# Six of nine key-value pairs of a fused attention and feed-forward layer are moved into the first batches of attention

## The chip, the cores and the metric

The kernel runs on all 8 cores of one Trainium2 chip. Each core computes one batch element by itself and the cores exchange nothing. The metric is the device time in microseconds of the slowest core. All times below are of one profiled execution, on its slowest core (core 3), unless they are called a median.

## The reference

One layer, with DEPTH = 1, on 2048 latent tokens and 256 context tokens of width 1024. The input is RMS-normed and modulated with a shift and a scale that come from the condition vector. One projection gives queries (16 heads of 64), keys and values (4 heads), Fourier channels and gate logits.

```python
h_c = modulate(rms_norm(ctx, g_norm_mix), csh_m, csc_m)
kc, vc = split(h_c @ w_in[:, Q_W:V_END])          # context: keys, values only
h_x = modulate(rms_norm(x, g_norm_mix), sh_m, sc_m)
qx, kx, vx, fx, glx = split_in_proj(h_x @ w_in)
qx, kx = apply_rope(rms_norm(qx, g_q)), apply_rope(rms_norm(kx, g_k))
attn_x = blocked_attention(qx, concat([kc, kx]), concat([vc, vx]))
mix_x = merge_branches(attn_x, fx, glx, ...)      # gates, DFT branch, projections
x = x + gt_m * mix_x
x = x + gt_f * swiglu(modulate(rms_norm(x, g_norm_ffn), sh_f, sc_f), w_gate_up, w_down)
return rms_norm(x, g_final)
```

## The kernel before

Each of the five engines runs its own written-out list of instructions, and semaphores tie the lists together. Tokens are worked on in 18 tiles of 128 rows: 16 latent and 2 context. Two tiles make a pair, so there are 9 pairs (NKP). The work goes in this order.

**Norms and transposes.** SyncE loads the tiles of x (`load_x`) into ten slots. ScalarE squares each tile and makes the reciprocal root of the mean (`square_x`, `rstd_x`), VectorE scales the tile (`norm_x`), TensorE transposes it (`turn_first`) and VectorE copies the result to hT or hcT (`first_copy`). Before the change this is done for all 18 tiles ahead of anything else.

**Modulation.** GpSimd starts four loads of w_ada (ADA_FIRST) once the tile that ADA_AFTER names is there, tile 9, with w_kv ahead of the fourth, and then the first half of w_q. TensorE turns each block of w_ada into columns (`ada_cols`), VectorE makes the scale and shift out of them, and then hT is modulated in place: block 0 (four tiles) by VectorE (`modulate`), block 1 by ScalarE, blocks 2 and 3 and the context by GpSimd, all three engines at once.

**Keys, values and first queries.** For each pair, `kv` makes keys (16 matmuls of 256 columns in one bank) and values (16 more in another). VectorE and ScalarE norm and rotate the keys (`k_heads`, `k_add`, `k_scale`, `rstd_k`), TensorE transposes them (`turn_k`) and ScalarE copies them to kT. Four groups of queries (`q_mm`, `first_heads`, `first_rotate`, `turn_q`) are made between pairs 4 to 7. All 9 pairs are done before attention.

**Attention.** There are 32 units of 18 steps. A step is a score (`qk`, two matmuls of 512 columns), an exponential on ScalarE (1024 columns) and the products (`av`). Two steps make a batch, so there are 288 batches (NB). `plan()` writes out by hand which piece of other work stands in each batch's slot on TensorE: the remaining queries (q, qt), the Fourier projection (f), the late columns and rows of w_ada (ac, ar), the transforms (ch, gx, px, pq, pp) and three quarters of the mixing with its gates (m0 to m3). A piece of size 2 takes the slots of two batches. In the plan before, batches 0 to 283 each hold one such unit and batches 284 to 287 hold none. The loads that these pieces need are issued by GpSimd, and most wait for an earlier piece to be done:

```python
for i in range(8):
    late.setdefault(0 if i == 0 else END["ac", i - 1] + 1 if i <= 4 else END["ar", i - 5] + 1, []).append(i)
```

The piece ac 0 stands in batch 4 and ac 1 in batch 11. The 896 KB block of w_mix for column block L = 27 is loaded once the piece m1 of L = 23 is done (batch 283), that of L = 28 once m1 of L = 24 is done.

**After attention.** TensorE does the mixing for L = 24 to 31 (groups of 28 matmuls for each), while w_o, the last four blocks of w_mix and eight tiles of x are loaded. Then come the output projection, the feed-forward part and the final norm.

Of the kernel before, what the change touches and what calls it, by code (L numbers as in the profile page):

```python
# [38 lines left out]
 hrTq kln krs qsq qhw qred qad qhr qln qra qrs moda modg fps fe fs ff ch che gx gxe pq pqe pp ppd px pxd ar arh ard  # L39
# [24 lines left out]
ADA_AFTER = 9  # L64
# [21 lines left out]
def av_steps(b):  # L86


    u, j = divmod(b, UB)
    if j == 0:  # L90
        kts = [-3, -2, -1] if u else []
    elif j == 1:
        kts = []
    elif j == 2:
        kts = [0, 1, 2]
    else:
        kts = [2 * j - 3, 2 * j - 2]
    return [u * NKT + kt for kt in kts]


def plan():
# [4 lines left out]
    for fg in range(4):  # L106
        f = [("f", fg * 4 + tb) for tb in range(4)]
        longs += [("q", 4 + 2 * fg), f[0], late.pop(0), ("q", 5 + 2 * fg), f[1], f[2], late.pop(0), f[3]]
# [7 lines left out]
    for L in range(24):  # L116
        for part in (0, 2, 3, 1):
            longs.append(("m%d" % part, L, (L // 8 + 1) * 8 * UB + UB))
        for _ in range((2 if L % 3 == 0 else 1) if nq < 28 else 1):
            if nq < 32:  # L120
                longs.append(("q", nq, 0))
                nq += 1
    size = dict(q=2, f=2, ac=1, ar=2, pq=1, pp=1, m0=2, m1=2, m2=2, m3=1)
    shorts = []
# [4 lines left out]
    bank = 0  # L129
    cur, left = None, 0  # L130
    for b in range(NB):
        if left == 0:
# [3 lines left out]
            if cur:  # L136
                left = size[cur[0]]
                bank ^= 1
        if cur:
            n = size[cur[0]]  # L140
# [42 lines left out]
def build(debug=False):  # L183
# [150 lines left out]

    def st(a, n=1):
# [40 lines left out]
    def q_turned(i):  # L376
        return (s["hrTe"], NKP + i + 1) if i < 4 else (s["hrTq"], i - 3)
# [26 lines left out]
    def tensor(h):  # L404
# [23 lines left out]
        def turn_first(t):  # L428
            b = t % 3
            if t >= 3:  # L430
                hT_done(w, t - 3)
            turn_x(t, b, xnb[t % 4], t + 1)
# [11 lines left out]
        def kv(i):  # L444
            bk = 3 + 2 * (i % 2)
            if i < 2:
                w.wait_ge(s["mod"], 1)
            elif i < 4:
                w.wait_ge(s["moda"], 1)
            else:  # L450
                w.wait_ge(s["modg"], i // 2 - 1)
            w.wait_ge(s["d_wkv"], 16)
            for kv_, b in enumerate((bk, bk + 1)):
                take(b)
                for a in range(2):
                    ins = group(bank(b)[:, a * 256:a * 256 + 256], 8, lambda k: h_tile(2 * i + a, k),
                                lambda k: Wkv[:, k, kv_ * 256:kv_ * 256 + 256])
                ins.then_inc(s["vps"] if kv_ else s["kps"], 1)
            leave(bk, (s["hsq"], i + 1), (s["hw"], i + 1))
            leave(bk + 1, (s["ve"], i + 1))  # L460
# [22 lines left out]
        def turn_q(i, b):  # L483
# [4 lines left out]
            ins.then_inc(s["hrT"], 1)  # L488
            leave(b, q_turned(i))

        def qk(n):
            u, kt = divmod(n, NKT)
            qb, c = divmod(u, 8)
            p, b0 = c // 4, (n % 2) * 2
            for i in (3, q_ready(qb, c) - 1):
# [159 lines left out]
        for t in range(NKT):  # L655
# [4 lines left out]
        for i in range(NKP):  # L660
            kv(i)
            if i >= 2:
                turn_k(i - 2)
            if 4 <= i < 8:
                if i == 4:
                    hT_done(w, 17)
                q_mm(i - 4, (i - 4) % 3, 0, 1)
        turn_k(7)
        turn_k(8)
        for i in range(4):  # L670
            turn_q(i, (7, 6)[i % 2])
# [89 lines left out]
    def scalar(h):  # L761
# [5 lines left out]
        def square_x(t):  # L767
            c0 = 96 + ((t // 2) % 4) * 4
            w.wait_ge(r["d_x"][t % 10], 16 * (t // 10 + 1))
            if t >= 2:  # L770
                w.wait_ge(s["sq"], t - 1)
            h.activation(out=junk[t % 2], in_=xr[t % 10], func=AF.Square, scale=1.0 / 32.0, accum_out=st(c0 + t % 2)).then_inc(s["sq"], 1)
# [15 lines left out]
        def turned_q(i, b):  # L788
            w.wait_ge(s["hrT"], NKP + i + 1)
            copy(q_out(i), bank_bf(b)[:, 0:512].rearrange("p (c t) -> p c t", c=4)).then_inc(s["hrTe"], 1)  # L790
# [9 lines left out]
        for p in range(NKP):  # L800
            square_x(2 * p)
            square_x(2 * p + 1)
            rstd_x(p)

# [18 lines left out]
        w.wait_ge(s["modp"], 5)  # L823
        hT_done(w, 17)
        for k in range(8):
            v = hT[:, 1, k, :]
            ins = h.activation(out=v, in_=v, func=AF.Identity, scale=mcol(0)[:, k:k + 1], bias=mcol(1)[:, k:k + 1])
        ins.then_inc(s["moda"], 1)
        for i in range(NKP):
# [3 lines left out]
            h.activation(out=hsq_k[i % 2], in_=bank(3 + 2 * (i % 2)), func=AF.Square, scale=0.125).then_inc(s["hsq"], 1)  # L833
            w.wait_ge(s["vps"], i + 1)
            copy(V[:, 2 * i:2 * i + 2, :, 0:64], bank(4 + 2 * (i % 2)).rearrange("p (t h d) -> p t h d", t=2, h=4)).then_inc(s["ve"], 1)
            if i >= 2:
                turned_k(i - 2)
            rstd_k(i)
            if 4 <= i < 8:
                square_q(i - 4, (i - 4) % 3, hsq_f[i % 2])  # L840
            if i >= 6:
                rstd_q(i - 6)
        turned_k(7)
        rstd_q(3)
        turned_k(8)
        for i in range(4):
            turned_q(i, (7, 6)[i % 2])
# [26 lines left out]
        for b in range(NB):  # L874
            for n in (2 * b, 2 * b + 1):
                w.wait_ge(s["qk"], n + 1)
                pt_free(w, n)
                h.activation(out=PT(n), in_=bank((n % 2) * 2, 2), func=AF.Exp, scale=1.0).then_inc(s["exp"], 1)  # L878
            for kind, i, bk in done_before(b):
# [670 lines left out]
```

## Time and profile before

| what | us |
|---|---|
| median of 3 runs | 1403.44 (1402.55 to 1405.42) |
| the profiled execution | 1405.57 |
| its span, core 3 (first to last instruction) | 1404.0 |
| spans of the eight cores | 1397.0 to 1404.0 |
| TensorE busy | 1300.0 (93%) |
| ScalarE busy | 794.2 (57%) |
| VectorE busy | 518.7 (37%) |
| GpSimd busy | 142.9 (10%) |

The span is the time between the first and the last instruction of a core; the execution's own time is 1.6 us longer. TensorE's busy share is an average over stages that have different limits, so the stages are read one by one. The granted clock of TensorE is 0.988 on this core and between 0.988 and 0.990 on all.

### The profile page before, as it was taken

What the parts mean: (1) busy time and instruction counts of PE and PEld (TensorE: products, weight loads), DVE (VectorE), ACT (ScalarE), POOL (GpSimd) and SP (SyncE); (2) the same over time, 40 slices, a digit from 0 to 9 for tenths busy, and PEclk for the clock granted to TensorE, in tenths of its full rate; (3) what the DMA queues carried; (4) which work ended last, traced back from release to release, by engine and by line L of the source; (5) the groups of instructions that cost most, each with busy time, mean ns of one, the idle gap of its engine ahead of it and who ended that gap; (6) DMA issues with size and microseconds to landing.
All of it is one profiled execution on the core that took longest, in us unless ns stands there. A gap on an engine that the chain in (4) does not pass through costs nothing.

```text
span 1404.0 us, 28178 instructions; the slowest of 8 cores (1397.0 to 1404.0 us)
## 1 busy us (share of the span) xinstructions
PE 1300.0 (93%) x10768; PEld 646.5 (46%) x10768; DVE 518.7 (37%) x867; ACT 794.2 (57%) x988; POOL 142.9 (10%) x211
## 2 busy tenths in 40 slices
PE   3177999999999999999999998999999999999997
PEld 2165455444454544454444443544444444444443
DVE  4178356655334333232211132862211111224443
ACT  5234888878999999999999941771111111111110
POOL 1050111111112021010000000210000000000000
PEclk9998899999999999999999999999999999999999
DMA  8933332420422024223343387771526413022231
GB/s 252 189 66 80 57 71 56 91 58 9 80 33 49 2 54 80 42 40 55 54 91 69 54 147 167 179 244 41 91 41 110 75 31 60 1 91 106 105 120 60
DMA packets 24180, 115.86 MB, mean 83 GB/s; under 512 B 3569, under 2 KB 3698, under 8 KB 20082
## 3 DMA queue, kind: packets, MB, share of 16 engines
q0 software_dynamic: 9072, 65.54, 26.3%
q1 hardware_dynamic: 14978, 48.52, 10.6%
q8 instruction: 89, 1.46, 0.4%
q14 instruction: 41, 0.34, 0.1%
HBM read 162.81 MB, written 16.78 MB: 128 GB/s over the span
## 4 chain that ended last, share of the span: by engine, by line
PE 79%; DMA 9%; DVE 5%; issue 3%; ACT 3%; SPq 1%; POOL 0%; DVEq 0%; ACTq 0%; POOLq 0%
PE PS L418 44%; PE PS L503 12%; PE PS L754 11%; PE PS L519 10%; DMA x_scratch<-SB 3%; DMA SB<-rope_k 3%; DVE SB L919 3%; ACT SB L878 2%; DMA SB<-x 1%; DMA SB<-w_mix 1%; PE PS L517 1%; PE PS L487 1%; PE PS L622 0%; DVE SB L930 0%; DVE SB L927 0%
## 5 line engine op out<-in xcount | busy, mean ns | idle before, releaser
L418 PE MATMUL PS<-SB 128*128 128x512 bf16 (+1 forms) x3328 | 748.0, 374 | 18.9 <-DVE SB L924 9.2
L878 ACT ACTIVATE SB<-PS 128x1024 bf16<-128x1024 f32 x576 | 561.8, 1024 | 72.6 <-PE PS L503 66.8
L418 PEld LDWEIGHTS PS<-SB 128*128 128x128 bf16 x3328 | 304.1, 98 | 380.3 <-issue 89.9
L919 DVE TENSOR_TENSOR SB<-PS,SB 128x512 f32<-128x512 f32 (+2 forms) x294 | 194.2, 676 | 399.6 <-PE PS L418 253.9
L503 PE MATMUL PS<-SB 64*128 64x512 bf16 x1152 | 225.0, 389 | 6.0 <-ACT SB L878 3.5
L909 ACT ACTIVATE SB<-PS 128x512 f32<-128x512 f32 x88 | 52.4, 597 | 241.2 <-PE PS L418 240.1
L519 PE MATMUL PS<-SB 128*128 128x65 bf16 x4608 | 188.0, 194 | 0.4 <-ACT SB L878 0.4
L519 PEld LDWEIGHTS PS<-SB 128*128 128x128 bf16 x4608 | 159.9, 97 | 52.0 <-issue 51.1
L919 DVE TENSOR_TENSOR SB<-SB 128x512 f32<-128x512 f32 (+3 forms) x210 | 143.0, 693 | 43.1 <-POOL SB L1258 23.5
L754 PE MATMUL PS<-SB 128*128 128x512 bf16 x704 | 152.1, 379 | 1.0 <-DVE SB L919 1.0
L927 DVE SCALAR_TENSOR_TENSOR SB<-SB,PS 128x512 f32<-128x512 f32 x64 | 44.0, 687 | 192.0 <-PE PS L418 192.0
L503 PEld LDWEIGHTS PS<-SB 64*128 64x128 bf16 x1152 | 56.2, 93 | 121.6 <-issue 99.6
L754 PEld LDWEIGHTS PS<-SB 128*128 128x128 bf16 x704 | 68.8, 98 | 84.3 <-issue 1.5
L912 ACT ACTIVATE SB<-SB 128x1024 bf16<-128x1024 f32 x16 | 16.9, 1056 | 138.6 <-DVE SB L919 138.6
L930 DVE COPY SB<-PS 128x512 bf16<-128x512 bf16 (+2 forms) x94 | 48.5, 518 | 88.2 <-PE PS L622 41.5
L425 PE MATMUL PS<-SB 128*128 128x128 bf16 x272 | 27.8, 265 | 55.7 <-DVE SB L923 55.0
L1256 POOL TENSOR_SCALAR SB<-SB 128x1 f32<-128x1 f32 (+1 forms) x60 | 22.0, 366 | 500.3 <-DVE SB L993 255.5
L860 ACT ACTIVATE SB<-PS,SB 128x512 f32<-128x512 f32 x64 | 44.1, 689 | 43.5 <-PE PS L418 32.7
L1258 POOL TENSOR_TENSOR SB<-SB 128x1 f32<-128x1 f32 (+1 forms) x60 | 66.4, 1107 | 8.9
L425 PEld LDWEIGHTS PS<-SB 128*128 128x128 bf16 x272 | 22.4, 119 | 63.5 <-issue 60.0
L1253 POOL DMA_DIRECT2D SB<-w_mix x32 | 18.0, 564 | 320.5 <-PE PS L418 320.5
L927 DVE SCALAR_TENSOR_TENSOR SB<-SB 128x1024 f32<-128x1024 f32 (+3 forms) x27 | 26.4, 991 | 41.9 <-POOL SB L1258 39.4
(68 smaller groups left out, 365.5 us busy)
## 6 DMA issues: line engine op xcount, KB each, us to landing
SB<-w_mix POOLq DMA_DIRECT2D x32, 896.0 KB, 8.1
SB<-x SPq DMA_DIRECT2D x32, 512.0 KB, 13.9
SB<-w_ada POOLq DMA_DIRECT2D x12, 1024.0 KB, 8.4
SB<-w_gu POOLq DMA_DIRECT2D x11, 1024.0 KB, 8.0
x_scratch<-SB SPq DMA_DIRECT2D x16, 512.0 KB, 7.3
SB<-x_scratch SPq DMA_DIRECT2D x16, 512.0 KB, 3.3
out<-SB SPq DMA_DIRECT2D x16, 512.0 KB, 2.6
SB<-w_dn POOLq DMA_DIRECT2D x2, 2048.0 KB, 20.6
```

The source lines that it names most:

```text
L418: ins = h.matmul(out, lhsT=lhs(k), rhs=rhs(k), start=k == 0, stop=k == n - 1 and not more)
L425: ins = h.transpose(out=bank_bf(b)[:, k * 128:(k + 1) * 128], in_=xn[:, k * 128:(k + 1) * 128], identity=ident)
L503: ins = h.matmul(bank(b0 + hh), lhsT=kT[hh * 64:(hh + 1) * 64, p, kt * 128:kt * 128 + 128], rhs=qT[hh * 64:(hh + 1) * 64, qb, c, :], start ...
L519: ins = h.matmul(bank(4 + hh)[:, t * 65:t * 65 + 65], lhsT=PT(n)[:, hh * 512 + t * 128:hh * 512 + t * 128 + 128], rhs=V[:, kt, 2 * p + hh, ...
L754: ins = h.matmul(bank(b), lhsT=acts[i][:, t * 128:(t + 1) * 128], rhs=Wds[0][:, i, nb * 512:(nb + 1) * 512] if i < 16 else Wds[1][:, i - 1 ...
L860: h.activation(out=out, in_=bank(b), func=AF.Tanh, scale=0.5, bias=bgate[:, jb:jb + 1]).then_inc(sem, 1)
L878: h.activation(out=PT(n), in_=bank((n % 2) * 2, 2), func=AF.Exp, scale=1.0).then_inc(s["exp"], 1)
L909: h.activation(out=sg[g % 2], in_=bank(b), func=AF.Silu, scale=1.0).then_inc(s["sg"], 1)
L919: return h.tensor_tensor(out=out, in0=a, in1=b, op=op)
L927: return h.scalar_tensor_tensor(out=out, in0=a, scalar=sc, in1=b, op0=op0, op1=op1)
L930: return h.tensor_copy(out=out, in_=in_)
L1258: h.tensor_tensor(out=out, in0=out, in1=mhalf[:, 0:n], op=ALU.pow).then_inc(sem, 1)
```

## The change

- Only 12 tiles (NFIRST) are normed and transposed ahead, and the w_ada loads start when tile 7 is there. The loads of tiles 12 to 17 wait until the fourth block of w_ada has landed, and these tiles are transposed two at a time in attention's batches 0 to 2.
- `keys_values` replaces `kv` and makes either the keys (bank 6) or the values (bank 7) of a pair. Three pairs (NPRE) and the four query groups are made ahead of attention. In batches 0 to 5 (NJOIN = 6) one pair each is made: its keys ahead of the batch's first score, its values between the scores.
- Block 0 is modulated by VectorE alone; GpSimd waits for that and then modulates blocks 1 and 2, and later block 3 in two halves and the context. ScalarE modulates nothing.
- The table of rotations for keys and queries is made before the columns of w_ada.
- The plan starts its pieces in batch 6. Two pieces (m1 of L = 22 and 23) take one slot in place of two, so that batches 6 to 287 are all filled. By the new plan ac 0 stands in batch 16 and ac 1 in batch 19, and m1 of L = 23 in batch 287, so that the load for L = 27 comes at the end of attention.
- Transposed queries have a semaphore of their own, a score waits for its keys, and the products of steps 0 to 4 are done together in batch 3.

```diff
+NPRE = 3
+NJOIN = NKP - NPRE
+NFIRST = 12
-ADA_AFTER = 9
+ADA_AFTER = 7
...
+    elif b == 3:
+        kts = [0, 1, 2, 3, 4]
...
+        if fg == 0:
+            longs += [("q", 4), f[0], ("q", 5), f[1], f[2], late.pop(0), f[3], late.pop(0)]
...
-    for b in range(NB):
+    for b in range(NJOIN, NB):
...
-        for i in range(NKP):
-            kv(i)
-            if i >= 2:
-                turn_k(i - 2)
...
+        for i in range(NPRE):
+            keys_values(i, 0)
+            keys_values(i, 1)
+            if i < 2:
+                q_mm(2 * i, 2 * i, 0, 1)
+                q_mm(2 * i + 1, 2 * i + 1, 0, 1)
+        turn_k(0)
...
         for b in range(NB):
+            if b < NKP - 1:
+                turn_k(b + 1)
+            if b < NJOIN:
+                keys_values(b + NPRE, 0)
+                if b < 3:
+                    turn_first(NFIRST + 2 * b)
+                    turn_first(NFIRST + 2 * b + 1)
             if 2 * b + 2 < NSTEP:
                 qk(2 * b + 2)
+            if b < NJOIN:
+                keys_values(b + NPRE, 1)
...
 (ScalarE, batch b)
+            if b < NKP - 1:
+                turned_k(b + 1)
             for n in (2 * b, 2 * b + 1):
                 w.wait_ge(s["qk"], n + 1)
...
+                if b < NJOIN:
+                    if n % 2 == 0:
+                        square_k(b + NPRE)
+                    else:
+                        values(b + NPRE)
+                        rstd_k(b + NPRE)
+            if b == 0:
+                norms_x(NKP - 1)
...
 (GpSimd)
         w.wait_ge(s["modp"], 5)
+        w.wait_ge(s["mod"], 1)
+        hT_done(w, NFIRST - 1)
+        modulate(hT[:, 1, :, :], 0)
+        modulate(hT[:, 2, :, :], 0)
...
-            at = max([at] + list(mixes))
+            at = min(max([at] + list(mixes)), NB - 1)
...
 (SyncE)
+        w.wait_ge(r["d_ada"][3], 16)
+        for t in range(NFIRST, NKT):
+            load_x(t)
```

## Rows read from the trace of the kernel before

**Rows 1.** Busy time by stage: us, then each engine, granted clock, DMA share, GB/s.

```profile
0.00:142.00 142.00, 67.51 (x644) 53.98 (x645) 75.36 (x128) 58.84 (x126) 24.26 (x37) 0.97 0.65 147
...
159.00:812.00 653.00, 641.53 (x7149) 320.94 (x7148) 241.91 (x438) 582.66 (x641) 77.00 (x87) 1.00 0.29 55
812.00:818.50 6.50, 5.20 (x101) 3.58 (x100) 1.38 (x2) 5.71 (x7) 0.53 (x1) 1.00 0.78 106
818.50:873.00 54.50, 50.10 (x224) 22.10 (x223) 15.95 (x25) 11.00 (x16) 2.64 (x5) 0.94 0.90 188
```

**Rows 2.** Timeline: GpSimd's first loads; ScalarE's squares of tiles 7 and 14.

```profile
28.43 1.84 POOL L1253 DMA_DIRECT2D SB<-w_ada  x3 [27.74 <-DMA SB<-x]
...
24.27 1.04 ACT L772 ACTIVATE SB<-SB 128x1024 bf16<-128x1024 f32 x1
...
43.56 1.06 ACT L772 ACTIVATE SB<-SB 128x1024 bf16<-128x1024 f32 x1 [6.14 <-DMA SB<-x]
```

**Rows 3.** Loads of w_ada: the first three's landing, then the fourth's issue and landing.

```profile
DMA to landing us min/median/max: 13.8/21.9/29.7
...
L1253 POOL DMA_DIRECT2D SB<-w_ada x1: 537/537/537, 31.0 to 31.0; - x1
...
DMA to landing us min/median/max: 43.3/43.3/43.3
```

**Rows 4.** Two loads at 98 us with nothing beside them: issue, KB, us to landing.

```profile
98.69 0.58 POOL L1253 DMA_DIRECT2D SB<-w_f  x1
...
SB<-w_f POOLq DMA_DIRECT2D x1, 1024.0 KB, 10.1
SB<-w_q POOLq DMA_DIRECT2D x1, 1024.0 KB, 14.8
```

**Rows 5.** VectorE's modulations, at 80 us, and by shape in 880 to 960 us.

```profile
80.00 5.25 DVE L924 TENSOR_SCALAR SB<-SB 128x512 bf16<-128x512 bf16 x8
...
L924 DVE TENSOR_SCALAR SB<-SB 128x512 bf16<-128x512 bf16 x32 | 10.7, 408 | 5.6 <-ACT SB L765 5.6
```

**Rows 6.** Timeline of TensorE: first keys, one pair, pair with queries, first score, queries.

```profile
85.61 13.50 PE L418 MATMUL PS<-SB 128*128 128x256 bf16 x96 [9.18 <-DVE SB L924]
...
99.17 3.66 PE L418 MATMUL PS<-SB 128*128 128x256 bf16 x32
...
112.05 5.38 PE L418 MATMUL PS<-SB 128*128 128x512 bf16 x40
...
142.01 1.04 PE L503 MATMUL PS<-SB 64*128 64x512 bf16 x4 [1.03 <-ACT SB L765]
...
158.01 1.04 PE L418 MATMUL PS<-SB 128*128 128x512 bf16 x4
```

**Rows 7.** Groups by shape in 0 to 142 us: busy, mean ns.

```profile
L919 DVE TENSOR_TENSOR SB<-PS,SB 128x512 f32<-128x512 f32 x26 | 16.7, 685 | 10.8 <-ACT SB L833 10.6
...
L968 DVE TENSOR_REDUCE SB<-SB 128x8 f32<-128x512 f32 x9 | 6.1, 675 | 0.0
...
L833 ACT ACTIVATE SB<-PS 128x512 f32<-128x512 f32 x9 | 5.4, 598 | 8.5 <-PE PS L418 8.5
...
L772 ACT ACTIVATE SB<-SB 128x1024 bf16<-128x1024 f32 x18 | 18.9, 1050 | 36.7 <-DMA SB<-x 24.3 <-DMA SB<-ctx 12.4
```

**Rows 8.** The piece ac 0 on TensorE, the load that follows it, its landing.

```profile
155.88 0.95 PE L439 MATMUL PS<-SB 128*128 128x2 bf16 x32
...
157.38 0.61 POOL L1253 DMA_DIRECT2D SB<-w_ada  x1 [2.27 <-PE PS L439]
...
DMA to landing us min/median/max: 8.1/8.1/8.1
```

**Rows 9.** After attention: the loads for L = 27 and 28, and TensorE's wait.

```profile
812.43 0.53 POOL L1253 DMA_DIRECT2D SB<-w_mix  x1 [15.36 <-PE PS L418]
...
834.04 0.53 POOL L1253 DMA_DIRECT2D SB<-w_mix  x1 [14.44 <-PE PS L418]
...
847.39 24.98 PE L418 MATMUL PS<-SB 128*128 128x512 bf16 x103 [4.40 <-DMA SB<-w_mix]
```

More of the change, by code:

```diff
@@ L118, in plan @@
             longs.append(("m%d" % part, L, (L // 8 + 1) * 8 * UB + UB))
-        for _ in range((2 if L % 3 == 0 else 1) if nq < 28 else 1):
+        for _ in range((2 if L % 2 == 0 else 1) if nq < 28 else 1):
             if nq < 32:
@@ L123, in plan @@
     size = dict(q=2, f=2, ac=1, ar=2, pq=1, pp=1, m0=2, m1=2, m2=2, m3=1)
+    length = lambda it: 1 if it[:2] in (("m1", 22), ("m1", 23)) else size[it[0]]
     shorts = []
@@ L136, in plan @@
             if cur:
-                left = size[cur[0]]
+                left = length(cur)
                 bank ^= 1
         if cur:
-            n = size[cur[0]]
+            n = length(cur)
             slots[b].append((cur[0], cur[1], n - left, n, 6 + bank))
@@ L654, in tensor @@
         w.wait_ge(s["d_ident"], 16)
-        for t in range(NKT):
+        for t in range(NFIRST):
             turn_first(t)
@@ L799, in scalar, with norms_x @@
         h.activation(out=scond, in_=cond, func=AF.Silu, scale=1.0).then_inc(s["scond"], 1)
-        for p in range(NKP):
+        def norms_x(p):
             square_x(2 * p)
@@ L803, in scalar @@
             rstd_x(p)
+        for p in range(NFIRST // 2):
+            norms_x(p)
         def rstd_k(i):
@@ L821, in rstd_q, with square_k @@
             h.activation(out=st(c0 + 8, 8), in_=st(c0 + 8, 8), func=AF.Exp, scale=-0.5).then_inc(s["qrs"], 1)
[L823 to L829, printed above, removed]
+        def square_k(i):
             w.wait_ge(s["kps"], i + 1)
@@ L1044, in vector @@
             copy(mcol(2 * j + 1), modraw[:, 0, :, j]).then_inc(s["modp"], 1)
-        hT_done(w, 17)
+        hT_done(w, NFIRST - 1)
         modulate(0)
-        q_table(0)
-        w.wait_ge(s["tabq"], 1)
-        for i in range(NKP):
-            k_heads(i)
-            if i:
-                k_scale(i - 1)
-            k_add(i)
-            if i >= 7:
-                first_rotate(i - 7)
-            if i >= 5:
-                first_heads(i - 5)
-        k_scale(8)
+        k_heads(0)
+        k_add(0)
+        first_heads(0)
+        k_scale(0)
+        first_heads(1)
+        first_rotate(0)
+        k_heads(1)
+        k_add(1)
+        first_rotate(1)
+        first_heads(2)
+        k_scale(1)
+        first_heads(3)
         first_rotate(2)
+        k_heads(2)
+        k_add(2)
         first_rotate(3)
+        norm_x(NFIRST)
+        norm_x(NFIRST + 1)
         def fold(fg, piece):
@@ L1172, in vector @@
         folds = {END["f", 4 * fg + 3] + 2 + piece: (fg, piece) for fg in range(4) for piece in range(3)}
-        tables = {2: 1, END["q", 7] + 10: 2, END["q", 15] + 10: 3}
+        tables = {NJOIN + 1: 1, END["q", 7] + 10: 2, END["q", 15] + 10: 3}
         for b in range(NB + 1):
+            if b < NJOIN:
+                k_heads(b + NPRE)
+                k_scale(b + NPRE - 1)
+                k_add(b + NPRE)
+                if b < 3:
+                    first_copy(NFIRST + 2 * b)
+                    first_copy(NFIRST + 2 * b + 1)
+                if b < 2:
+                    norm_x(NFIRST + 2 * b + 2)
+                    norm_x(NFIRST + 2 * b + 3)
+            elif b == NJOIN:
+                k_scale(NKP - 1)
             for kind, i, bk in done_before(b):
@@ L1377, in sync @@
         h.dma_start(out=cs_t, in_=cs_d).then_inc(s["d_cs"], 16)
-        for t in range(4, NKT):
+        for t in range(4, 8):
             load_x(t)
@@ L1381, in sync @@
         load_tabq(0)
+        for t in range(8, NFIRST):
+            load_x(t)
+        w.wait_ge(r["d_ada"][3], 16)
+        for t in range(NFIRST, NKT):
+            load_x(t)
         w.wait_ge(s["tabk"], 1)
```

158 lines of the change are left out of this document (89 added, 69 removed).

## The prediction

> **What bounds the kernel now.** I read the busy times by stage first. From 159 to 812 us TensorE is busy 641.5 of 653 us and ScalarE 582.7, so attention goes at TensorE's pace; ahead of attention TensorE is busy only 67.5 of 142 us [rows 1]. All of TensorE's work has to be done in any order, so the change can win only idle time of TensorE, most of which lies ahead of 142 us. Then I read the waits and the timeline there. TensorE's first keys come at 85.6 us, behind VectorE's modulation [rows 6], which hangs on the fourth block of w_ada. Its load was issued at 31.0 and took 43.3 us, so it landed at 74.4 [rows 3]. From the first keys to the first score it is another 56.4 us (85.61 to 142.01) [rows 6]. The last view is the stretch behind attention, where TensorE waits 4.4 us for a block of w_mix and DMA is 0.90 busy [rows 1, 9].
>
> **The fourth block of w_ada.** GpSimd's loads started at 28.43, when tile 9 was there. ScalarE squared tile 7 at 24.27 without waiting, so tile 7 had landed by then and the loads start at about 24.6 [rows 2]. Landing times before were 42.2, 51.1 and 59.5 for the first three and 74.4 for the fourth, which has w_kv ahead of it [rows 2, 3]. So a block takes some 8.5 us while tiles of x are loaded beside it. With no such load, two blocks issued 0.6 us apart at 98.7 landed 10.1 and 14.8 us after issue, so 5.3 us apart [rows 4]. After the change four tiles and the rotation tables are beside the blocks, not eight and the tables. I let the first two blocks cost what they did (13.8 and 8.9 us) and the three others 5.3 us each: 24.6 + 13.8 + 8.9 + 15.9 = 63.2 us. The bounds are 24.6 + 10.1 + 4 x 5.3 = 55.9 (nothing beside them) and 74.4 - 3.8 = 70.6 (only the earlier start counts). I take 63.2.
>
> **From there to the first keys.** The last columns on TensorE and VectorE's small operations take about 1.7 us. The rotation table no longer stands between them. Modulating block 0 took 5.25 us for 8 operations while GpSimd modulated too; 32 of the same took 10.7 us in a stretch where it did not, so 8 take 2.7 us [rows 5]. That gives 63.2 + 1.7 + 2.7 + 0.4 to the first matmul = 68.0 us, 17.6 us earlier than 85.61. GpSimd now starts block 1 at 67.6; its 16 operations of that size averaged 854 ns before, so block 1 takes at most 6.8 us and is there by 74.4, ahead of pair 2, which TensorE reaches 13 us after its first keys. The first half of w_q lands one block later, at 69 to 71.3; query 0 wants it at 74.6. Both are hidden by a few us.
>
> **From the first keys to the first score.** TensorE needs 6.6 us for pair 0, at half clock, then 3.5 us for each of two pairs and 1.7 for each of four query groups (5.2 less 3.5) [rows 6]: 20.5 us. VectorE is longer. A group, of keys or queries, is two products from PSUM, one reduction, one addition and one scaling, each spaced 0.6 us (685 and 675 ns with their overlap) [rows 7]: 3.2 us. Seven groups are 22.3, less the scaling of pair 2, which comes later, so 21.7. It starts 4.4 us after the first keys, behind the keys and ScalarE's square of 0.6. On the way it waits 3 us for ScalarE, where the norms of tiles 12 and 13 (two squares of 1.05, two readings and two small steps, 3.0 us) stand ahead of pair 2's square, and for short handoffs. Then the last query is turned and copied, 1.3 us. 4.4 + 21.7 + 3.0 + 1.3 = 30.4, so the first score stands at 98.4 us, where it stood at 142.0. Bounds: 27 with no such waits, 34 if VectorE and ScalarE meet GpSimd's modulation in all of it.
>
> **Batches 0 to 5.** Before, they ended at 159.0 (the last piece starts at 158.01) [rows 6], and held six pieces of 0.97 us. Now a batch holds turn_k 0.25, keys 1.75, a score 0.33, values 1.75, another 0.33 and products 0.6: 5.0 us. Batches 3 to 5 go at that, batch 3 with three more products, 15.9 in all. In batches 0 to 2 the chain is longer than TensorE's own work: ScalarE has norms of two tiles before batch 0's exponentials and of two more after them (3.0 us each), TensorE starts at half clock after a gap (3.4 us for the first 16 matmuls), and the transposes of two tiles wait for VectorE's k_heads, k_scale, k_add and two copies, some 6 us a batch. I get 9.9, 7.9 and 7.3 us, 25.1 together, with 1.5 for handoffs: 42.5 us. The floor is TensorE's own work, 34, the top 47. Batch 5 ends at 98.4 + 42.5 = 140.9, which is 18.1 us ahead of 159.0.
>
> **The pieces come six batches later.** The 284 units of the plan are all still there: six that before lay in batches 0 to 5 now lie behind, 6 x 0.97 = 5.8 us. Two are taken up by the two pieces that now fit one slot, the others fill batches 284 to 287, in which TensorE was idle for 1.3 us of 6.5 [rows 1]. turn_k of pairs 7 and 8 add 0.5. The sum is +5.0.
>
> **ac 1.** Its load waits for ac 0. Before, ac 0 ended at 156.8, the load was issued at 157.4 and took 8.1 us [rows 8], 8.7 us in all, and seven batches lay between. Now there are three: from the end of batch 16's piece to the piece of batch 19 TensorE has 2.5 + 2.45 + 0.66 = 5.6 us of work. It waits 3.1 us, and as TensorE is the bound, that is lost. Bounds: 0 (if ScalarE's pace stretches the batches) and 5.
>
> **The load for L = 27.** Before it was issued at 812.43, 6 us before attention's end, and was nearly done when w_o, the tiles of x and L = 28 came. L = 28, issued at 834.04, landed at 847.2, and TensorE stood 4.4 us [rows 9]. Now it is issued 0.4 us before the end and its 0.9 MB go ahead of w_o in GpSimd's queue. By bytes, 0.8 MB at the stretch's 188 GB/s [rows 1] are 4.3 us; by the queue's own pace, a block of w_mix beside tiles of x, 7.2. The wait gets longer by that; every later block comes later by as much, and the tail with it. I take 5.5; below, 0, if the queue has room.
>
> **Sum.** -18.1 + 5.0 + 3.1 + 5.5 = -4.5 us. The profiled execution took 1405.57 (its span 1404.0 and 1.6 around it), so its like would take 1401.1; against the median, 1403.4 - 4.5 = 1398.9 us. Less than 0.2% (2.8 us) is what this kernel's measurements can't tell from no change.
>
> **The rivals.**
> - *The later loads hide.* ac 1 and L = 28 cost nothing more. For it: both are transfers whose landing I only shift, and the DMA share in attention is 0.29 [rows 1]. Against it: TensorE already waits at L = 28. 1398.9 - 8.6 = 1390.3 us. Chance 0.17.
> - *w_ada lands late, and the kernel is slower.* If GpSimd's loads gain nothing from having fewer tiles beside them, only the start is earlier, the fourth lands at 70.6, and everything behind is 7.4 us later: 1406.3. It decides from 70.5 us on. For it: the spacing fell only to 7.4 us over the last two blocks before, with little of x left. Against it: 5.3 us in [rows 4]. Chance 0.20.
> - *The engines get in each other's way in batches 0 to 5.* GpSimd modulates block 3 and the context there, 24 operations. The modulation of VectorE took 0.66 us beside GpSimd and 0.33 alone [rows 5]. If each of VectorE's two additions and scalings in batches 1 to 3 waits for one operation of GpSimd (0.65 us), it is 1.3 us a batch, 4 us in all: 1402.9, no change to measure. The Trainium skill, "SBUF — State Buffer", section "SBUF: two separate sides", says that an instruction of VectorE with two SBUF inputs and one of GpSimd lock each other out of a shared port for their whole length; by that rule this rival would hold, since the additions read two SBUF operands. Chance 0.18.
> - *As forecast*, all terms near their middle, 1396 to 1400.5: chance 0.45.
>
> **How the numbers follow.** Faster are the forecast and the first rival, 0.62; no change is the third, 0.18; slower the second, 0.20. The range holds the first rival and the second: 1388 to 1408, which leaves out the cases where the six batches run at TensorE's floor (8 us less) and where several bounds meet above. The likeliest case alone is 1396 to 1400.5.
>
> **What would show it.** The first 256-column matmul at 68 us, the first score at 98, the end of batch 5 (the last group of 16 values) at 141; one wait of TensorE of 3 us for w_ada some 25 us later; TensorE's wait for w_mix at 9 to 10 us, not 4.4; VectorE's first modulation at 2.7 us. The prediction is wrong if the fourth block of w_ada comes after 70 us or before 57, if batches 0 to 5 take over 47 us, or if attention's end moves by other than 10 us (-18.1 + 5.0 + 3.1).

## The result, and the profile after

The changed kernel took 1412.98 us (median of four runs, 1412.26 to 1413.57) beside 1403.52 for the kernel before on the same chip: ratio 1.0066, 95% interval 1.0048 to 1.0083. It is slower by 9.5 us, where 4.5 us less were forecast. In this and the following comparisons a few runs in which one die was disturbed are left out.

First the spans, as a program on eight cores ends with its slowest. Two of the eight rows of the kernel after:

```profile
core 0: 1398.4 us, clock 0.987
...
core 5: 1410.6 us, clock 0.985
```

The profiled execution took 1412.47, 6.9 more than that of before. The mean of the eight spans rose from 1400.3 to 1406.4, so this is no matter of one core.

The busy times by stage on core 5, in the columns of [rows 1]:

```profile
0.00:99.50 99.50, 37.28 (x372) 28.06 (x373) 47.47 (x87) 33.63 (x75) 18.20 (x28) 0.96 0.87 193
99.50:140.50 41.00, 36.83 (x366) 27.45 (x366) 24.31 (x39) 28.77 (x53) 16.35 (x24) 0.94 0.01 2
...
142.00:148.00 6.00, 3.08 (x39) 1.76 (x39) 0.92 (x2) 4.18 (x6) 0.59 (x1) 1.00 0.73 167
148.00:181.00 33.00, 29.32 (x338) 14.65 (x334) 12.26 (x22) 26.76 (x29) 4.47 (x5) 0.93 0.38 66
181.60:188.50 6.90, 6.86 (x91) 4.33 (x92) 2.67 (x7) 2.81 (x3) 0.53 (x1) 0.64 0.46 80
...
229.00:233.00 4.00, 3.47 (x36) 2.03 (x36) 3.54 (x7) 1.02 (x1) 0.00 (x0) 0.74 0.00 0
233.00:820.00 587.00, 574.66 (x6331) 286.27 (x6330) 203.86 (x362) 522.60 (x576) 66.38 (x76) 1.00 0.28 53
820.00:875.00 55.00, 46.26 (x214) 20.45 (x211) 15.75 (x25) 9.62 (x14) 3.17 (x6) 0.91 0.96 198
```

Read the last-but-two figure of a row, the granted clock, beside TensorE's busy time. Up to 140.5 the start does what it should. Then come three stretches in which TensorE waits, or works with the clock at 0.93, 0.64 and 0.74 of full speed; the stretch of before that holds the same batches stood at 1.00 [rows 1].

**The start.** TensorE's timeline, answering [rows 3, 6]:

```profile
62.64 0.99 PE L457 MATMUL PS<-SB 128*128 128x2 bf16 x32 [9.26 <-DMA SB<-w_ada]
67.40 19.17 PE L437 MATMUL PS<-SB 128*128 128x256 bf16 x128 [3.77 <-DVE SB L973]
...
98.12 0.59 PE L506 MATMUL PS<-SB 128*128 128x128 bf16 x4 [3.43 <-DVE SB L968]
99.53 1.04 PE L523 MATMUL PS<-SB 64*128 64x512 bf16 x4 [0.82 <-ACT SB L791]
```

The fourth block of w_ada is used at 62.6, the first keys come at 67.4 and the first score at 99.5. GpSimd had started the loads at 21.7, and the four blocks landed at 35.3, 42.8, 49.4 and 62.5.

**Batches 6 and 7.** TensorE's timeline behind the joined batches (L486 is turn_k, L523 a score, L539 products, L437 at 512 columns a piece of the plan):

```profile
141.04 0.38 PE L486 MATMUL PS<-SB 128*128 128x128 bf16 x4 [0.62 <-DVE SB L968]
143.17 0.39 PE L523 MATMUL PS<-SB 64*128 64x512 bf16 x2 [1.75 <-ACT SB L919]
143.49 0.66 PE L539 MATMUL PS<-SB 128*128 128x65 bf16 x16
144.09 0.39 PE L523 MATMUL PS<-SB 64*128 64x512 bf16 x2
144.43 1.02 PE L437 MATMUL PS<-SB 128*128 128x512 bf16 x4
145.29 0.39 PE L486 MATMUL PS<-SB 128*128 128x128 bf16 x4
147.42 0.39 PE L523 MATMUL PS<-SB 64*128 64x512 bf16 x2 [1.75 <-ACT SB L919]
```

and ScalarE's beside it:

```profile
141.51 0.59 ACT L791 COPY SB<-PS 128x512 bf16<-128x512 bf16 x1 [0.58 <-PE PS L486]
141.99 1.95 ACT L919 ACTIVATE SB<-PS 128x1024 bf16<-128x1024 f32 x2
145.76 0.59 ACT L791 COPY SB<-PS 128x512 bf16<-128x512 bf16 x1 [1.82 <-PE PS L486]
146.25 3.78 ACT L919 ACTIVATE SB<-PS 128x1024 bf16<-128x1024 f32 x4
```

A ring closes here. The score of the batch needs a bank that an exponential frees. ScalarE does the batch's copy of turned keys first, and can't until turn_k has run. TensorE in turn has nothing between turn_k and that score: the keys of the next pair, which stood there in batches 0 to 5, are at an end, and products and piece come behind it. So turn, copy, exponential and score go one after another, twice. All eight cores show 0.62 + 1.75 + 1.75 = 4.1 us of waiting. On seven of them the clock falls, for 3.4 to 10.2 us; on four of the seven it is down before the second wait is over. Two rows show it, core 1 and core 4 from 141 to 153:

```profile
141.00:153.00 12.00, 8.28 (x58) 3.62 (x58) 1.86 (x3) 7.36 (x10) 0.59 (x1) 0.65 0.79 150
...
141.00:153.00 12.00, 8.87 (x107) 4.71 (x108) 3.52 (x7) 10.00 (x13) 1.49 (x3) 1.00 0.91 172
```

The window does not hold the same work on both, as core 1 comes to batch 6 a microsecond later. At the same work, from the first score of batch 6 to that of batch 10, core 4 took 11.1 us and core 1, with the same waits and 10.2 us of half clock, 14.8; in before it was 9.6 on every core.

**ac 1.** TensorE's wait, in GpSimd's timeline the issue of its load [rows 8]:

```profile
172.45 0.62 POOL L1320 DMA_DIRECT2D SB<-w_ada  x1 [7.21 <-PE PS L457]
```

```profile
181.64 0.99 PE L457 MATMUL PS<-SB 128*128 128x2 bf16 x32 [4.11 <-DMA SB<-w_ada]
182.56 0.61 PE L523 MATMUL PS<-SB 64*128 64x512 bf16 x2
```

Issue to use is 9.2 us. The score behind it is at half clock (0.61 against 0.39 above).

**Batch 38.** VectorE's timeline, and the wait of TensorE that it ends:

```profile
223.26 1.29 DVE L968 TENSOR_TENSOR SB<-PS,SB 128x512 f32<-128x512 f32 x2 [3.17 <-ACT SB L825]
224.47 0.68 DVE L1042 TENSOR_REDUCE SB<-SB 128x8 f32<-128x512 f32 x1
225.06 2.42 DVE L968 TENSOR_TENSOR SB<-SB 128x1023 f32<-128x1023 f32 x3
227.40 0.14 DVE L979 CAST SB<-SB 128x1 bf16<-128x1 f32 x1
227.46 0.67 DVE L976 SCALAR_TENSOR_TENSOR SB<-SB 128x512 f32<-128x512 f32 x1
228.38 0.21 DVE L1222 RECIPROCAL SB<-PS 128x8 f32<-128x8 f32 x1 [0.24 <-DVE SB L976]
228.69 0.69 DVE L968 TENSOR_TENSOR SB<-PS,SB 128x512 bf16<-128x512 f32 x1
```

```profile
229.53 0.27 PE L537 MATMUL PS<-SB 128*128 128x260 bf16 x1 [2.70 <-DVE SB L968]
```

With these pieces six batches later, query pair 8, a fold piece and a rotation table now meet on VectorE in batch 36, the first of unit 4, in which the sums of unit 3 are read (L1222 and the product behind it). The reading stands last in the line, and the products of the new unit, which TensorE comes to in batch 38, wait for the banks that it holds.

**The tail**, answering [rows 9]:

```profile
820.10 0.53 POOL L1320 DMA_DIRECT2D SB<-w_mix  x1 [12.94 <-PE PS L437]
820.82 0.53 POOL L1320 DMA_DIRECT2D SB<-w_o  x1 [0.20 <-issue]
835.72 0.53 POOL L1320 DMA_DIRECT2D SB<-w_mix  x1 [14.37 <-PE PS L437]
```

```profile
853.42 6.77 PE L437 MATMUL PS<-SB 128*128 128x512 bf16 x18 [8.74 <-DMA SB<-w_mix]
```

**The ledger.** From the records of all eight cores (each stretch's length, TensorE's gaps over 20 ns in it, and half of its busy time at half clock; means, the points of time medians):

| | before | after |
|---|---|---|
| first score | 139.1 | 98.9 |
| first score of batch 6 | 155.4 | 142.1 |
| from there to attention's end: length | 659.1 | 677.0 |
| idle in it | 17.3 | 25.2 |
| lost to half clock in it | 0.6 | 6.0 |
| the rest, work | 641.1 | 645.9 |
| behind attention: length | 586.1 | 587.8 |

So 13.3 us are gained at batch 6; attention gives back 17.9 (7.8 idle, 5.4 clock, 4.7 work) and the tail 1.7. That is +6.3, as the mean span says (+6.1). The wait ahead of batch 6's first score lies ahead of the stretch, in the 142.1. On cores 0 and 6 about 120 matmuls have no record in either kernel, which counts some 17 us of work as idle there; on the other six cores idle time is 13.1 and 21.0 and work 645.2 and 650.1, so the differences hold. The plan also places the late query pairs otherwise (two behind every second column block and not every third), which the list of the change leaves out; TensorE's waits over 0.5 us behind 330 us of the trace hardly differ, 2.7 us in before on core 3 and 3.2 in after on core 5.

### The profile page after: what moved, and what is told of

Its sections match the earlier page's. It is cut to its first block, busy times and chain, and to the rows that moved or that the text cites. A ratio compares the mean times of both kernels' runs of the same rounds, so it can differ in the third digit from the quotient of the medians.

```text
span 1410.6 us, 28188 instructions; the slowest of 8 cores (1398.4 to 1410.6 us)
## 1 busy us (share of the span) xinstructions
PE 1300.4 (92%) x10768; PEld 646.6 (46%) x10768; DVE 517.1 (37%) x867; ACT 788.5 (56%) x980; POOL 154.1 (11%) x227
## 4 chain that ended last, share of the span: by engine, by line
PE 77%; DMA 9%; DVE 5%; ACT 4%; issue 3%; SPq 1%; POOL 0%; DVEq 0%; ACTq 0%; POOLq 0%
PE PS L437 42%; PE PS L523 11%; PE PS L780 11%; PE PS L539 10%; DMA x_scratch<-SB 4%; DVE SB L968 3%; DMA SB<-w_ada 3%; ACT SB L919 3%; DMA SB<-w_mix 1%; DMA SB<-x 1%; PE PS L537 1%; DVE SB L979 1%; PE PS L642 1%; PE PS L506 0%; ACT SB L825 0%
## 5 line engine op out<-in xcount | busy, mean ns | idle before, releaser
L437 PE MATMUL PS<-SB 128*128 128x512 bf16 (+1 forms) x3328 | 749.0, 374 | 19.7 <-DMA SB<-w_mix 8.7
L437 PEld LDWEIGHTS PS<-SB 128*128 128x128 bf16 x3328 | 303.7, 98 | 381.9 <-issue 90.8
L968 DVE TENSOR_TENSOR SB<-PS,SB 128x512 f32<-128x512 f32 (+3 forms) x294 | 194.4, 676 | 416.3 <-PE PS L437 253.3
L523 PE MATMUL PS<-SB 64*128 64x512 bf16 x1152 | 225.0, 389 | 9.3 <-ACT SB L919 6.8
L539 PE MATMUL PS<-SB 128*128 128x65 bf16 x4608 | 188.8, 194 | 0.0
L539 PEld LDWEIGHTS PS<-SB 128*128 128x128 bf16 x4608 | 161.0, 97 | 51.5 <-issue 50.0
L523 PEld LDWEIGHTS PS<-SB 64*128 64x128 bf16 x1152 | 56.6, 93 | 122.6 <-issue 100.7
L1320 POOL DMA_DIRECT2D SB<-w_mix x32 | 17.9, 560 | 320.1 <-PE PS L437 320.1
```

The costliest lines, as they stand in the source:

```text
L437: ins = h.matmul(out, lhsT=lhs(k), rhs=rhs(k), start=k == 0, stop=k == n - 1 and not more)
L523: ins = h.matmul(bank(b0 + hh), lhsT=kT[hh * 64:(hh + 1) * 64, p, kt * 128:kt * 128 + 128], rhs=qT[hh * 64:(hh + 1) * 64, qb, c, :], start ...
L539: ins = h.matmul(bank(4 + hh)[:, t * 65:t * 65 + 65], lhsT=PT(n)[:, hh * 512 + t * 128:hh * 512 + t * 128 + 128], rhs=V[:, kt, 2 * p + hh, ...
L968: return h.tensor_tensor(out=out, in0=a, in1=b, op=op)
```

## The experiments

Two theories stood after the traces. The first: the start gains what it should, and separate late handoffs, each paid in full and again in clock, take it back; put right, the kernel is faster than before. The second: the loss is spread, the engines are too full for the joined start, and a wait taken away comes back elsewhere. The ratios below stand as they were measured and are not the quotients of the two medians beside them.

**The tail alone, on the kernel before (b1_l27).** The load for L = 27 held back to attention's end:

```diff
+                if L == 27:
+                    w.wait_ge(s["av"], NSTEP - 3)
                 mix_load(L)
```

> The kernel before, with one wait added: the load for L = 27 is issued three steps before attention's end, not 6 us before it. Theory (the tail's loss comes from this load standing in GpSimd's queue ahead of w_o): TensorE's wait for w_mix grows from 4.4 to 8 to 10 us, the kernel takes 4 to 6 us more, 1408 to 1409. Rival (the queue has room, and the longer wait of the changed kernel came from elsewhere, for one from its transfers being on another core's memory at that time): the wait stays at 4 to 6 us and the time within 1 us of before.

Measured: 1407.4 us against 1404.9, ratio 1.0023 (1.0012 to 1.0034), between the two theories; mean span +1.9 us. The profiled core's wait in the tail:

```profile
848.12 22.12 PE L418 MATMUL PS<-SB 128*128 128x512 bf16 x88 [7.85 <-DMA SB<-w_mix]
```

It looks like 3.4 us more than the 4.40 of [rows 9]; over the eight cores this wait ranges from 4.9 to 8.6, where before has 4.4 to 6.0. The term is about 2 us, not 5.5.

**w_o behind w_mix's last blocks, on before (b3_wo) and on after (a2_wo).**

```diff
-        load_k(Wo, wo_d, s["d_wo"], 8)
         for L in range(28, 32):
             mix_load(L)
+        load_k(Wo, wo_d, s["d_wo"], 8)
```

> The kernel before, with w_o loaded behind the last four blocks of w_mix. Theory (the blocks stand in a queue behind 2 MB of w_o): TensorE's 4.4 us wait for w_mix and the half clock behind it go, 5 to 7 us less, 1397 to 1398.5, if w_o still lands before the output projection (54 us after attention's end). Rival (the whole stretch is bound by its bytes, 10 MB at about 190 GB/s): the wait moves to w_o and the gain is under 1 us.

Measured on before: 1402.2 us (two runs) against 1404.9, mean span -1.2, less than the theory has. The wait for w_mix shrinks, and TensorE waits for w_o instead, 4.2 to 5.6 us on every core, as the rival said, though the gain is more than its 1 us:

```profile
840.87 24.33 PE L418 MATMUL PS<-SB 128*128 128x512 bf16 x110 [1.35 <-DMA SB<-w_mix]
869.93 0.58 PE L418 MATMUL PS<-SB 128*128 128x512 bf16 x1 [4.73 <-DMA SB<-w_o]
```

> The changed kernel (1413.0 us) with w_o loaded behind the last blocks of w_mix, so that tiles 27 to 31 of the mixing get the queue first; nothing else. On the kernel before this gave 1402.2 us beside 1404.9, its mean core 1.3 us less. Theory (what the late block L=27 costs in the tail is the difference of the two 8.7 and 4.4 us waits, 2 us at most, not 5.5): 1409 to 1411.5, the mean core 2 to 3 us less. Rival (my forecast's 5.5 us): 1406 to 1408.5.

Measured on after: 1409.8 us against 1413.0, mean span -2.4; the profiled core's wait:

```profile
849.37 21.01 PE L437 MATMUL PS<-SB 128*128 128x512 bf16 x90 [4.42 <-DMA SB<-w_mix]
```

The order of this queue is worth about 3 us in either kernel by the times, 1.2 and 2.4 by the mean spans. With w_o out of the way, the part behind attention is as long with the late load as without it (585.0 us in a2_wo, 584.9 in b3_wo), so the late load can't have cost 5.5.

**The distance of ac 1 alone, on before (b2_ac).** ac 0 and ac 1 put in batches 10 and 13, three batches apart as the change has them, where before has seven:

```diff
+        if fg == 0:
+            longs += [("q", 4), f[0], ("q", 5), f[1], f[2], late.pop(0), f[3], late.pop(0)]
...
```

> The kernel before, with the order of the first pieces as in the changed plan: ac 0 in batch 10, ac 1 in batch 13, three batches later in place of seven. Theory (attention goes at TensorE's pace, so a wait for w_ada is lost in full, and with it the time at half clock behind it): a wait of 3 to 5 us before ac 1 and 2 us of half clock, 5 to 6.5 us in all, 1408.5 to 1410. Rival (attention takes the wait up, since ScalarE has work in store): under 2 us.

Measured: 1410.2 us against 1404.9, ratio 1.0030 (1.0010 to 1.0049), mean span +4.3: the theory's, not the rival's. The wait is there at the same size:

```profile
177.56 0.99 PE L442 MATMUL PS<-SB 128*128 128x2 bf16 x32 [4.06 <-DMA SB<-w_ada]
```

Across the eight cores it is 2.3 to 4.2 us, 3.0 on the mean, and each core is then at half clock for 3.4 or 6.8 us. So the wait's size in my sum (3.1) was right, and what it costs is about 1.4 times that.

**ac 1 further away, on after (a5_ac).**

```diff
-            longs += [("q", 4), f[0], ("q", 5), f[1], f[2], late.pop(0), f[3], late.pop(0)]
+            longs += [("q", 4), f[0], ("q", 5), late.pop(0), f[1], f[2], late.pop(0), f[3]]
+        elif fg == 1:
+            longs += [f[0], ("q", 6), late.pop(0), ("q", 7), f[1], f[2], late.pop(0), f[3]]
```

> The changed kernel with the adaLN blocks asked for further apart (ac 0 in batch 12, ac 1 in 17, ac 2 in 24, ac 3 in 31, and fc1 group 4 ahead of pair 6 of queries); nothing else. The changed kernel is at 1413.0 us and a ratio of 1.0066. Theory (each late operand costs its wait in full and then a stretch at half clock, and nothing behind it absorbs that): the 4.11 us wait for w_ada at 181.6 and the half clock of 6.8 us behind it (3.4 lost) go, 1405.5 to 1408, ratio 1.001 to 1.003. Rival (the block that is late only moves the wait to another one of the moved steps, or the wait is absorbed by the steps behind it): 1411 to 1414.

Measured: 1410.7 us, ratio 1.0049 (1.0028 to 1.0071); mean span -3.2 against after. Less than expected, and the spans say why:

```profile
core 0: 1408.7 us, clock 0.983
core 1: 1399.6 us, clock 0.988
core 2: 1400.3 us, clock 0.989
core 3: 1406.0 us, clock 0.989
core 4: 1399.4 us, clock 0.988
```

Cores 1 and 4 no longer wait, core 2 for 1.0 us; the other five still wait 2.0 to 3.2. The three that are free end at 1399.8 on the mean, the five at 1406.1. Of these 6.3 us, 4.0 lie in attention, where the block is waited for; the other 2.4 lie behind attention, where the same five also wait longer for w_mix, and why is open. The program still ends with a core that pays both.

**Something between turn_k and the score, on after (a6_fill).** In batches 6 and 7 the piece and one step of products go ahead of the first score:

```diff
+            if first:
+                for kind, i, part, nparts, bk in SLOTS[b]:
+                    fill(kind, i, part, nparts, bk)
+                av(steps.pop(0))
             if 2 * b + 2 < NSTEP:
                 qk(2 * b + 2)
```

> The changed kernel with, in batches 6 and 7 alone, the piece of turn_k and one step of the products ahead of the first score instead of behind it; nothing else. Theory (the copy of turned keys and the exponentials are what the next score waits for, 0.6 + 1.8 + 1.8 us, and half a clock for 3.4 to 10.2 us follows on seven cores): the waits fall to under 1 us in all and the half clock goes, 1406.5 to 1410, ratio 1.002 to 1.0045. Rival (the wait is for ScalarE's work as such, which is no shorter in another order): 1411.5 to 1414.

Measured: 1410.4 us, ratio 1.0046 (1.0030 to 1.0062), mean span -1.9, just outside the theory's range and further from the rival's. The scores of batches 6 and 7 now:

```profile
142.57 0.39 PE L523 MATMUL PS<-SB 64*128 64x512 bf16 x2 [0.53 <-ACT SB L926]
...
145.96 0.39 PE L523 MATMUL PS<-SB 64*128 64x512 bf16 x2 [0.64 <-ACT SB L926]
```

Over the eight cores, waits and clock loss here fell from 4.1 + 2.5 to 2.2 + 0.6 us, so -3.8. But the wait for ac 1 with its clock grew by 0.9, its load being no earlier, and the part behind attention by 1.8. The stall was a matter of order, not of ScalarE's work as such; more than half of what its removal gains is given back at the next two transfers.

**The reading ahead of the fold, on after (a4_read).**

```diff
+            if b % UB == 0 and b:
+                read_values(b // UB - 1)
             if b in folds:
                 fold(*folds[b])
```

> The changed kernel with the sums of a unit read on VectorE ahead of the other work of its batch (the fold piece and the queries' table) instead of behind it; nothing else. Theory (the 2.70 us wait at 229.5 is for a bank that the reading holds, with 1.7 us lost to half clock behind it; the reading comes earlier and the rest of VectorE's work later by about 2 us in each unit): 1408.5 to 1411, ratio 1.0035 to 1.005, with a new wait of up to 2 us at batch 23, where the pair of queries now holds its bank longer. Rival (what the reading gains there the later bank of queries loses again, in the same unit or another): 1411.5 to 1414.5.

Measured: 1412.7 us, ratio 1.0063 (1.0042 to 1.0085), mean span +0.3: the rival's. The products no longer wait, the transposes for the turn of attention values do:

```profile
231.76 0.38 PE L642 MATMUL PS<-SB 128*128 128x128 bf16 x4 [2.14 <-DVE SB L979]
```

The new wait is for a bank that VectorE empties behind the same fold and table. The queue was too long for one batch, in whatever order.

**The score back behind the values, on after (a9_order).** One part of the change undone in batches 0 to 5:

```diff
-            if 2 * b + 2 < NSTEP:
-                qk(2 * b + 2)
             if b < NJOIN:
                 keys_values(b + NPRE, 1)
+            if 2 * b + 2 < NSTEP:
+                qk(2 * b + 2)
```

> The changed kernel (1413.0 us) with one part undone: in batches 0 to 5 the first score stands behind keys and values instead of between them; the products stand behind both in either. Theory (the order is worth little, since TensorE is the engine that is full in these batches, 35.6 of 43.3 us at work, and ScalarE's copies of one tile pass beside the other's matmuls): 1411.5 to 1415. Rival (without the score between them the values stand and wait for the copies of the keys' bank, and the exponentials come 3.4 us later in each batch): 1416 to 1428, all of it in batches 0 to 5.

Measured: 1412.3 us, ratio 1.0060 (1.0043 to 1.0077), not to be told from 1.0066; mean span -1.3. From the first score to batch 6 it took 42.4 us on the mean of the cores, against 43.3. A score between keys and values is worth nothing by itself.

**Several together, on after (c1_all, c2_all).** First set: ac 1 in batch 21, five behind ac 0, w_o behind, the piece alone ahead of the score, the reading ahead of the fold.

> The changed kernel with four mends: ac 1 five batches behind ac 0, w_o behind the w_mix blocks, the pieces of batches 6 and 7 ahead of the first score, and the read-out of a unit's products ahead of the fold on VectorE. Theory (the 18 us won before batch 6 are there and are lost again in four places: 5.8 us in batches 6 and 7, 6.5 at ac 1, 4.4 in batch 38, 4.9 behind attention): 14 to 20 us less than the changed kernel, 1393 to 1399. Rival (the gain was never there for attention as a whole; its pace sets itself by ScalarE or by TensorE's total work): at most the 5 us of the tail come back, 1407 or more.

Measured: 1403.4 us against 1404.9, ratio 0.9983 (0.9972 to 0.9995), mean span 1397.8. The theory's range is missed by 4 us, for there are new waits of 1.8 and 1.3 us at 184 and 230, both for banks behind VectorE. The second set has the better spread of ac and two more edits:

```diff
+                k_scale(b + NPRE - 1)
                 k_heads(b + NPRE)
-                k_scale(b + NPRE - 1)
                 k_add(b + NPRE)
```

> The changed kernel with all edits of the start together: adaLN blocks 0 to 3 spread as in a5_ac, piece and product step ahead of the first score in batches 6 and 7, the keys' scale ahead of the heads on VectorE in the first six batches, the reading ahead of the fold, and w_o loaded behind w_mix's blocks. c1_all, an earlier set of such edits, gave 1403.4 us and 0.9983. Theory (the losses add): 1396 to 1401, ratio 0.993 to 0.997, faster than the kernel before (1405.7 there) by what the start gains, 13 us on the mean of the cores, less what the heavier first units still lose. Rival (what is left over is spread through attention, contention of engines rather than single waits): 1402 to 1405, no better than c1_all.

Measured: 1402.9 us (two runs, 1400.3 and 1405.5), mean span 1395.3. The median is in the rival's range and the faster run in the theory's, so this run decides nothing by its time. Two waits were left over, 2.14 us at batch 38 and 1.6 us at 298 to 307. Both are behind fold pieces on VectorE that stand in one batch with query pairs, or in the next.

**VectorE's long work spread (c3_fold).** As c2, and:

```diff
-        folds = {END["f", 4 * fg + 3] + 2 + piece: (fg, piece) for fg in range(4) for piece in range(3)}
-        tables = {NJOIN + 1: 1, END["q", 7] + 10: 2, END["q", 15] + 10: 3}
+        folds = {END["f", 4 * fg + 3] + after: (fg, piece) for fg, at in enumerate(((2, 3, 4), (2, 4, 5), (2, 4, 6), (2, 4, 6))) for piece, after in enumerate(at)}
+        tables = {NJOIN + 1: 1, END["q", 7] + 6: 2, END["q", 15] + 10: 3}
```

> c2_all with VectorE's long work spread: the three pieces of each fold stand in batches in which no pair of queries is read out (at the end of the group + 2, 4 and 5 or 6, the first group as before), and the queries' table 2 is scaled four batches earlier. c2_all was at 1402.9 us (two runs) beside 1404.0 of the kernel before, and its mean core at 1395.3. Theory (the single waits of 2.14 us at 217 to 224 us and 1.6 us at 298 to 306 us are for banks behind folds and tables, each with 1.7 us lost to half clock on most cores): both go, 5 to 7 us less: 1395 to 1399 us, ratio 0.993 to 0.997. Rival (VectorE's work is the limit of these units, so that the waits come back in other batches): 1401 to 1404.

Measured: 1397.1 us against 1403.8 of before, ratio 0.9950 (0.9935 to 0.9964), mean span 1391.2. That is the theory's range, and it beats both kernels. The wait at batch 38 is gone. That near 300 only changed its form. A copy of ScalarE now stands behind VectorE, and the exponential behind that copy holds up a score, with 3.4 us of half clock on every core:

```profile
304.27 0.39 PE L525 MATMUL PS<-SB 64*128 64x512 bf16 x2 [2.12 <-ACT SB L928]
```

**The same cures without the change (b4_rest).** On before: w_o behind, the reading first, folds and table spread, over batches that suit this plan and so not quite the same ones.

> The kernel before, without any part of the change, with the same three edits behind the start: w_o loaded behind w_mix's blocks, the sums read ahead of the fold, the folds and table 2 spread. Theory (the early start is worth its 13 us at batch 6 less 4 us of pieces that it hands on, so c3_fold must beat this by 4 to 8 us): 1398 to 1402 us here, ratio 0.996 to 0.999 (b3_wo alone gave 1402). Rival (these edits are what made c1_all and c2_all faster, and the early start is worth nothing in itself): 1393 to 1397, equal to c3_fold or better.

Measured: 1403.4 us, ratio 0.9991 (0.9978 to 1.0004), mean span 1398.4, slower than either range; c3_fold beats it by 6.3 us, as the theory had it (4 to 8). So these three cures are not what makes c3_fold fast. The joined start, with its own handoffs mended, is worth 1403.4 - 1397.1 = 6.3 us by the times and 7.3 by the mean spans. As b3_wo alone did better on before than the three cures, a stricter measure is c3_fold's gain over its before less b3_wo's over its own: 6.7 - 2.7 = 4.0 us by the times and 6.3 by the mean spans.

Waits over 0.5 us and, behind the plus sign, half of TensorE's busy time at half clock, by place (us, mean of eight cores; the tail is the 60 us behind attention's end):

| kernel | batches 6, 7 | ac 1 | batch 38 | tail | time |
|---|---|---|---|---|---|
| before | 0 | 1.1 + 0 | 0 | 5.4 + 2.4 | 1403.5 |
| after | 4.1 + 2.5 | 3.8 + 2.4 | 2.7 + 1.1 | 7.6 + 2.2 | 1413.0 |
| a5_ac | 4.1 + 1.4 | 1.6 + 0.8 | 2.7 + 1.7 | 7.7 + 2.0 | 1410.7 |
| a6_fill | 2.2 + 0.6 | 4.3 + 2.8 | 2.7 + 1.0 | 8.4 + 2.3 | 1410.4 |
| c2_all | 1.6 + 0 | 0.6 + 0.4 | 2.1 + 1.0 | 4.7 + 1.9 | 1402.9 |
| c3_fold | 1.7 + 0 | 0.5 + 0.2 | 0 | 5.2 + 2.0 | 1397.1 |

## Why the prediction was wrong

The sign was wrong, and the time lies outside the range (1388 to 1408). Step by step:

**The start: right in its points of time, in part by luck.** Forecast against core 5: w_ada 63.2 and 62.6, first keys 68.0 and 67.4, first score 98.4 and 99.5, end of batch 5 140.9 and about 140.5. VectorE's first modulation took 2.67 us, as worked out (2.7). But w_ada came in time because two errors met: its loads started at 21.7 us, 2.9 ahead of my 24.6, and took 2.3 longer to the fourth landing, the later blocks coming about 6.6 us apart and not 5.3. In the same way the first score was 1.1 us late and the six batches took 40.9 us, not 42.5.

**The start's gain: over-sized.** I set it against the one core whose profile I had read closely. That core of before is the latest starter: its loads of w_ada start at 28.4 us, those of the other seven at 22.7 to 26.8, and its first score stands at 142.0, the median core's at 139.1. Against the median the end of batch 5 is some 16 us earlier, not 18.1. Its lateness was that one execution's: in b1_l27, with the same start, the same core has the earliest first score, at 135.0; and in after the slowest core ends 4.2 us behind the mean of the eight, in before 3.7, so those 2 to 3 us were not won.

**"turn_k of pairs 7 and 8 add 0.5": the step that failed.** I priced turn_k by TensorE's time for its four transposes and didn't follow its chain: transposes, ScalarE's copy, the exponential behind the copy, the score behind that. Nothing covers it once there are no more keys to make. It costs 6.6 us in batches 6 and 7 (4.1 of waits, 2.5 of half clock), and 2.8 with the piece and a product step put in between (a6_fill).

**"The pieces come six batches later", +5.0: only half seen.** As TensorE's work it is right (4.7 us against 5.0). But the pieces take VectorE's work along, and it moves against the units, whose own work stays at multiples of nine batches. Three of VectorE's jobs fell on unit 4's first batch: 3.8 us that I had not priced at all. I looked at what each piece costs TensorE, never at what stands in line on VectorE in the batch it moves to. a4_read and c3_fold show that it is the jam that costs, not one job's place in it.

**ac 1, +3.1: the wait was right, its price was not.** 4.1 us on the profiled core, 3.8 on the mean, and 1.1, a wait for VectorE that is gone now, had stood nearby before. The half clock behind it (0.64 from 181.6 to 188.5) adds 2.4, which the sum had nowhere. Put alone into the kernel before, the same shift costs 4.3 us. Together the clock took 5.4 us in attention. [Rows 1] showed 1.00 for all of it, and I took that for a property of attention; it is one of attention with hardly a stall (3.4 us of half clock near 306 us on that core vanish in the rounding). The Trainium skill, "TensorE: Matmul & The Clock Gate", section "Part 1: The HAM clock gate", says that the array's clock has a lower level, which it takes when the engine has not been busy enough of late. The rows agree that there are two levels (0.39 and 0.61 us for the same score), and that the lower one follows waits; they also show core 4 spared where core 1 was not, with the same waits.

**The tail, +5.5: over-sized.** It is 1.7 in the ledger, 1.9 in b1_l27. The queue had nearly the room that was my lower bound.

**The rivals.** w_ada was not late. The engines got in each other's way at few places. VectorE's additions and scalings in batches 2 and 3 on core 5:

```profile
121.29 1.28 DVE L968 TENSOR_TENSOR SB<-SB 128x512 bf16<-128x512 f32 x2
...
128.12 1.74 DVE L968 TENSOR_TENSOR SB<-SB 128x512 bf16<-128x512 f32 x2
```

Of the twelve such operations in batches 0 to 5, only these four met one of GpSimd's. The later two took 0.94 and 0.88 us, where the others took 0.68. The earlier two took 0.68, and it was GpSimd's operation across them that took 1.62 us, not 0.55. The Trainium skill, "SBUF — State Buffer", section "SBUF: two separate sides", says that an instruction of VectorE with two SBUF inputs and one of GpSimd that reads SBUF lock each other out of a shared port. The rows agree: in both meetings one of the two waited. What the rival had wrong is how often they meet; VectorE lost 0.5 to 0.7 us in all on each core and not 4. And none of the rivals was the mechanism that decided, a chain of handoffs laid bare behind the moved work.

Sum on the mean of the cores: -13.3 at the first score of batch 6 (waits of 2.4 us in it), then +17.9: 4.2 for the rest of batches 6 and 7, 5.1 for ac 1 (less the 1.1 that stood there), 3.8 for batch 38, 4.7 of work, and almost nothing for the rest; and the tail +1.7. Of these, 0.7 us of other small waits in attention have no experiment of their own. Also open is what decides on a core whether the clock falls.

## What to carry to other kernels

A step that moves in a pipelined kernel has to be followed as a chain over all engines, with the question what TensorE has to do between its first and its last link; the price of its matmuls alone says nothing. When a planned queue of work is shifted, list for each other engine what falls into one batch with the work that doesn't shift. And where TensorE is the bound and at full clock, price a wait of 2 to 4 us at 1.4 to 1.7 times its length (b2_ac, batch 38 and ac 1 of after), set gains against the median core, and expect part of a gain to be handed back at the next transfer that did not get earlier.

## What the runs showed of the hardware

- In batches 6 and 7 of after, waits of 0.62, 1.75 and 1.75 us went with 3.4 to 10.2 us of half clock on seven of eight cores, and with none on the eighth.
- About as much waiting in other portions can cost more. In before, TensorE waits 0.7, 1.4 and (on some cores) 0.7 us near 300, with 3.4 us of half clock on three cores of eight. In b4_rest it waits 1.7 and 1.2 us there, and all eight cores are at half clock for 6.8 us. The idle time in attention is 17.3 us in both, the loss to clock 0.6 and 3.2. That is where the gain of b4_rest went: its tail is 1.9 us shorter.
- The eight cores of one execution, all with the same program, end up to 12 us apart (1398.4 to 1410.6 in after). Of the 12.2 us between core 0 and core 5, 5.5 stand already at the first score of batch 6, 2.0 come in attention and 4.7 behind it. Waits for the same block differ from core to core: 3.1 to 5.0 us for ac 1, 4.4 to 8.7 in the tail.
- Where an operation of VectorE with two SBUF inputs met one of GpSimd's, one of the two took longer (0.94 and 0.88 us for 0.68, or 1.62 for 0.55).
